# Projecting v with the tokens as the stationary side, and gathering it back from DRAM for neighbourhood attention

**Profile.** How to read it: one execution, slowest core, us unless ns; L and a number is a source line. 1 busy time by engine, 2 the same in 40 slices (tenths; PEclk the granted TensorE clock), 3 DMA queues, 4 the chain that set the end, 5 groups by cost and what they waited for, 6 DMA issues and landing times.

```text
span 1716.7 us, 21256 instructions
## 1 busy us (share of the span) xinstructions
PE 1665.7 (97%) x8029; PEld 1325.3 (77%) x8029; DVE 861.0 (50%) x1255; ACT 541.6 (32%) x934; POOL 312.5 (18%) x263
## 2 busy tenths in 40 slices
PE   5899999999999999799999999999999999999999
PEld 2568888866667887688888888888888888788787
DVE  3714886068775457845354444535444533433533
ACT  3412332178873035512221221222122222222221
POOL 0301221078735556400000000000000000100101
PEclk8999999999999999999999999999999999999999
DMA  9660104064113022012112121211211554364462
GB/s 379 251 240 27 37 25 80 13 145 81 44 44 135 26 110 110 31 56 67 61 43 86 49 67 55 77 52 43 86 52 40 194 220 142 137 245 147 137 241 100
DMA packets 114891, 179.14 MB, mean 104 GB/s; under 512 B 22167, under 2 KB 62321, under 8 KB 111497
## 3 DMA queue, kind: packets, MB, share of 16 engines
q1 hardware_dynamic: 112969, 175.08, 30.4%
q10 hardware_dynamic: 1728, 3.15, 0.5%
q0 software_dynamic: 128, 0.02, 0.0%
HBM read 145.18 MB, written 33.05 MB: 104 GB/s over the span
## 4 chain that ended last, share of the span: by engine, by line
PE 74%; DVE 2%; issue 1%; DMA 1%; ACT 1%; POOL 0%; SPq 0%; DVEq 0%; POOLq 0%
PE banks L101 21%; PE banks L103 21%; PE banks L102 21%; PE banks L997 2%; PE banks L1027 2%; PE banks L1333 2%; PE banks L1006 2%; DMA f_raw<-ff_rows 1%; PE banks L1014 1%; PE banks L983 1%; POOL h_lo L1993 0%; PE banks L2052 0%; DVE t_raw L1924 0%; PE banks L1316 0%; DVE f_lo L1788 0%
## 5 line engine op out<-in xcount | busy, mean ns | idle before, releaser
L1788 DVE TENSOR_TENSOR f_lo<-f_raw,f_hi 128x2048 fp32r<-128x2048 f32 x66 | 115.3, 1788 | 214.9 <-ACT f_hi L1638 214.9
L101 PE MATMUL banks<-f_hi 128*128 128x512 f32 x528 | 205.7, 390 | 5.7 <-DVE ff_scratch L1960 5.7
L101 PE MATMUL banks<-h_hi,wff_hi 128*128 128x512 f32 x528 | 206.2, 391 | 0.1
L103 PE MATMUL banks<-h_hi,wff_lo 128*128 128x512 f32 x528 | 205.5, 389 | 0.0
L103 PE MATMUL banks<-f_hi,f_lo 128*128 128x512 f32 x528 | 205.4, 389 | 0.0
L102 PE MATMUL banks<-f_lo,f_hi 128*128 128x512 f32 x528 | 205.4, 389 | 0.0
L102 PE MATMUL banks<-h_lo,wff_hi 128*128 128x512 f32 x528 | 205.4, 389 | 0.0
L2003 POOL TENSOR_TENSOR x_back<-x_back,ff_scratch 128x512 f32<-128x512 f32 x18 | 24.6, 1393 | 973.2 <-DVE ff_scratch L1960 973.1
L101 PE MATMUL banks<-h_hi,win_hi 128*128 128x512 f32 x384 | 153.2, 399 | 5.9 <-POOL h_lo L361 4.9
L102 PE MATMUL banks<-h_lo,win_hi 128*128 128x512 f32 x384 | 149.8, 390 | 0.0
L103 PE MATMUL banks<-h_hi,win_lo 128*128 128x512 f32 x384 | 149.8, 390 | 0.0
(11 more groups left out here) (229 smaller groups left out, 3109.8 us busy)
## 6 DMA issues: line engine op xcount, KB each, us to landing
f_raw<-in_w_down SPq DMA_DIRECT2D x66, 512.0 KB, 4.7
f_raw<-ff_rows SPq DMA_DIRECT2D x33, 512.0 KB, 6.1
ada_rest<-in_w_ada SPq DMA_DIRECT2D x16, 1024.0 KB, 7.5
wff_raw<-in_w_gate SPq DMA_DIRECT2D x11, 1024.0 KB, 5.3
wff_raw<-in_w_up SPq DMA_DIRECT2D x11, 1024.0 KB, 5.3
ff_rows<-ff_act_late SPq DMA_DIRECT2D x44, 256.0 KB, 2.0
ada<-in_w_ada SPq DMA_DIRECT2D x8, 1024.0 KB, 16.3
win_raw<-in_w_in SPq DMA_DIRECT2D x16, 512.0 KB, 4.1
```

What stands on the lines that cost most here:

```text
L101: pe.matmul(out, lhs[0], rhs[0], start=start, stop=False)
L103: return pe.matmul(out, lhs[1], rhs[0], start=False, stop=stop)
L1788: dve.tensor_tensor(f2_lo[:, part, cols], f2_raw[:, part, cols], f2_hi[:, part, cols].bitcast(F32), ALU.subtract).then_inc(f2_ready, 1)
```

**Old kernel.**

| | before |
|---|---|
| median of 3 runs | 1717.99 us (1716.57 to 1720.53) |
| profiled execution, own time | 1718.5 us |
| its span in the profile | 1716.7 us |
| TensorE matmul busy | 1665.7 us (97%) |
| VectorE / ScalarE / GpSimd busy | 861.0 / 541.6 / 312.5 us |
| mean granted TensorE clock | 0.993 |
| DMA | 179.14 MB, mean 104 GB/s |

**Reference program.**

```python
h = rmsnorm(x, g_attn) * (1 + scale1) + shift1        # 1536 tokens (512 + 1024) x 1024
z = h @ w_in                                          # 1024 x 2048: u | q | k | v, 512 each
q, k = rmsnorm(q, g_q), rmsnorm(k, g_k)               # per head of 64
# neighbourhood attention, 8 heads, tokens in rows of 64, window 8 rows x 16 columns
s = einsum('bqhd,brqkhd->bqhrk', q, k_window) * scale + bias
p = softmax(s);  a = einsum('bqhrk,brqkhd->bqhd', p, v_window)
f = fourier_mix(u, w_fmix)
x = x + gate1 * (concat(rmsnorm(f), rmsnorm(a)) @ w_o)
x = x + gate2 * swiglu(rmsnorm(x) * (1 + scale2) + shift2)
```

**Change tried.** v is projected per tile of 128 tokens: h is stationary and the 512 columns of the v weight move. The twelve results, token by feature, go to a DRAM tensor; attention loads them back by column block, so that the keys of a block lie on the partitions. The weights of v come in two pieces, split in four parts during the last k pair. The gathers on GpSimd, the transposes and the copies out of PSUM are gone. Two loads of the Fourier stage and one of the output projection wait for `pv_done` instead of the removed semaphores.

```diff
+    v_stage = at("v_stage", [128, 2, CH], F32, W + 4096)
+    wv_hi = [at("wv_hi", [128, 6, CH], F32R, X_AT + 49152), at("wv_hi_last", [128, 2, CH], F32R, W)]
...
@@ opening, SyncE
-            with sp.Fori(3, J_QK + 1) as j:
-                load_next(j)
+            load_next(3)
+            load_next(4)
+            sp.wait_ge(gate_stored, 64)
+            sp.wait_ge(ada_used, PIECES)
+            sp.dma_start(wv_raw[0][:], w_in[0:768, 3 * D_FOURIER:].rearrange("(k p) n -> p k n", p=128)).then_inc(wv_in, 16)
+            load_next(5)
+            sp.wait_ge(z_summed, 6 * (J_QK - 1) + 3)
+            sp.dma_start(wv_raw[1][:], w_in[768:D, 3 * D_FOURIER:].rearrange("(k p) n -> p k n", p=128)).then_inc(w_in_s[0], 16)
...
-            load_next(J_QK + 1)
...
+        def split_v_hi(act, m):
+            if m < 3:
+                act.wait_ge(wv_in, 16)
+            else:
+                act.wait_ge(w_in_s[0], 16 * J_QK)
+                act.wait_ge(z_summed, 6 * (J_QK - 1) + 3)
+            act.activation(wv_part(wv_hi, m), wv_part(wv_raw, m), ACT.Copy).then_inc(w_hi_s, 1)
+
+        def split_v_lo(dve, m):
+            dve.wait_ge(w_hi_s, 2 * J_QK + m + 1)
+            dve.tensor_tensor(wv_part(wv_lo, m), wv_part(wv_raw, m), wv_part(wv_hi, m).bitcast(F32), ALU.subtract).then_inc(w_ready, 1)
...
@@ opening, ScalarE
+            def store_v(t):
+                n = 6 * J_QK + t
+                act.wait_ge(z_summed, n + 1)
+                after(act, v_stored[t % 2], 16 * (t // 2))
+                act.activation(v_stage[:, t % 2], banks[:, t % 6], ACT.Copy).then_inc(bank_free, 1)
+                act.wait_ge(bank_free, n + 1)
+                act.dma_start(v_rows[128 * t:128 * t + 128, :], v_stage[:, t % 2]).then_inc(v_stored[t % 2], 16)
...
-                    if i % 3 == 2 and more:
+                    if i % 3 == 2 and isinstance(j, int) and j == J_QK - 1:
+                        for m in (2 * (i // 3), 2 * (i // 3) + 1):
+                            split_v_hi(act, m)
+                    elif i % 3 == 2:
                         split_hi(act, j + 1, i // 3)
...
-            for j in range(J_QK, J_V):
-                pair(j, "v", j + 1 < J_V)
+            for t in range(TT):
+                store_v(t)
+                if t == 0:
+                    norm_root(J_QK - 1, 5)
@@ opening, VectorE
             def splits(j, i):
-                if i % 3 == 2:
+                if i % 3 == 2 and isinstance(j, int) and j == J_QK - 1:
+                    for m in (2 * (i // 3), 2 * (i // 3) + 1):
+                        split_v_lo(dve, m)
+                elif i % 3 == 2:
                     split_lo(dve, j + 1, i // 3)
...
@@ opening, TensorE
-            for j in (J_QK, J_QK + 1):
-                for i in range(6):
-                    tile(j, i)
-                    before(head_sums, j, i)
+            for t in range(TT):
+                pe.wait_ge(bank_free, 6 * (J_QK - 1) + t + 1)
+                for k in range(KT):
+                    if t == 0 and k % 2 == 0:
+                        pe.wait_ge(w_ready, 2 * J_QK + k // 2 + 1)
+                    part = 0 if k < 6 else 1
+                    last = mm3(pe, banks[:, t % 6], [h[:, k, 128 * t:128 * t + 128] for h in (h_hi, h_lo)],
+                               [w[part][:, k - 6 * part] for w in (wv_hi, wv_lo)], k == 0, k == KT - 1)
+                last.then_inc(z_summed, 1)
+                if t == 0:
+                    head_sums(J_QK - 1, 5)
@@ attention, SyncE
+        def load_v(p, rest):
+
+            first, tiles = (2, 4) if rest else (0, 2)
+            for b in range(NB):
+                at_token = T_PROMPT * rest + KEY_COL[b]
+                for i in range(tiles):
+                    src = bass.AP(v_rows.tensor, (at_token + 4 * GRID_W * i) * D_FOURIER + 128 * p,
+                                  [[GRID_W * D_FOURIER, 4], [D_FOURIER, KCOLS], [1, 128]])
+                    sp.dma_start(v_tok[p][:, NVT * b + first + i], src).then_inc(v_in[p][rest], 16)
+        for s in range(2):
+            sp.wait_ge(v_stored[s], 32)
+        load_v(0, 0)
+        for s in range(2):
+            sp.wait_ge(v_stored[s], 8 * TT)
+        load_v(0, 1)
         for b in range(NB // 2, NB):
             sp.dma_start(mask[1][:, b - NB // 2], masks[:, MASK_COLS * b:MASK_COLS * b + MASK_COLS]
                          ).then_inc(mask_in[b], 16)
...
             load_bias(sp, rpb_pad, bias[p % 2], bias_in[p % 2], p)
+            load_v(p, 0)
+            load_v(p, 1)
             if p == 1:
                 for r, cols in enumerate((slice(0, T_PROMPT), slice(T_PROMPT, T))):
                     sp.dma_start(kept.u[:, :, cols], kept.u_scratch[:, cols].rearrange("(g p) t -> p g t", p=128)
...
@@ attention, GpSimd
-        stage_v(0)
...
-            if u % (2 * NCH) == 1 and u // (2 * NCH) + 1 < BLOCKS:
-                stage_v(u // (2 * NCH) + 1)
@@ attention, ScalarE and VectorE
-            m = block_at(s, 2)
-            if m is not None:
-                values_ready(m)
...
-            m = block_at(s, 1)
-            if m is not None:
-                values_ready(m)
@@ attention, TensorE
             if c == 0:
-                pe.wait_ge(v_act, NB * p + b + 1)
-                pe.wait_ge(v_dve, NB * p + b + 1)
+                pe.wait_ge(v_in[p][0], 16 * NB * (NVT if p else 2))
+            elif p == 0 and c == 1 and b == 0:
+                pe.wait_ge(v_in[0][1], 16 * NB * 4)
...
-                                     v_tok[:, b * NVT + V_TILE0[c] + j, 64 * hh:64 * hh + 64],
+                                     v_tok[p][:, b * NVT + V_TILE0[c] + j, 64 * hh:64 * hh + 64],
...
-        turn_v(0, 0)
-        turn_v(0, 1)
...
-            for part in range(2):
-                m = block_at(s, 2 - part)
-                if m is not None:
-                    turn_v(m, part)
@@ Fourier stage and second half, SyncE
-        sp.wait_ge(kept.v_staged, 2 * NB)
+        sp.wait_ge(kept.pv_done, NB * NCH)
...
-        sp.wait_ge(kept.v_staged, FT * NB)
+        sp.wait_ge(kept.pv_done, 2 * NB * NCH)
...
-        sp.wait_ge(kept.v_turned, 2 * FT * NB)
+        sp.wait_ge(kept.pv_done, PAIRS_A)
```

More of the change, by code:

```diff
@@ L150, in layer @@
         kept.u_stored = [sem(f"u_stored{s}") for s in range(2)]
+        kept.v_rows, kept.v_stored = nc.dram_tensor("v_rows", (T, D_FOURIER), F32).ap(), [sem(f"v_stored{s}") for s in range(2)]
         kept.w1_in = [sem(f"w1_in{s}") for s in range(2)]
@@ L162, in layer @@
         opening(nc, at, sem, banks, kept)
-        kept.qk_done, kept.v_staged, kept.v_turned = sem("qk_done"), sem("v_staged"), sem("v_turned")
+        kept.qk_done, kept.pv_done = sem("qk_done"), sem("pv_done")
         kept.o_done, kept.scored, kept.scale_copied = sem("o_done"), sem("scored"), sem("scale_copied")
@@ L220, in opening @@
     x = at("x_first", [128, TT, D], F32, X_AT)
-    kept.z = z = at("z", [128, 3 * FT * T], F32, X_AT)
+    kept.z = z = at("z", [128, 2 * FT * T], F32, X_AT)
     w1_hi = at("win1_hi", [128, 2, KT, 128], F32R, X_AT)
@@ L236, in opening @@
     dump_act = at("dump_act", [128, D], F32, W + 20480)
+    v_stage = at("v_stage", [128, 2, CH], F32, W + 4096)
+    wv_hi = [at("wv_hi", [128, 6, CH], F32R, X_AT + 49152), at("wv_hi_last", [128, 2, CH], F32R, W)]
+    wv_lo = [at("wv_lo", [128, 6, CH], F32R, X_AT + 61440), at("wv_lo_last", [128, 2, CH], F32R, WIN_RAW_AT)]
+    wv_raw = [at("wv_raw", [128, 6, CH], F32, X_AT + 61440), at("wv_raw_last", [128, 2, CH], F32, WIN_RAW_AT)]
     w_lo = at("win_lo", [128, 2, KT, 128], F32R, WIN_RAW_AT)
@@ L256, in opening @@
     z_summed, bank_free = kept.summed, sem("z_bank_free")
-    u_stored = kept.u_stored
+    u_stored, v_rows, v_stored, wv_in = kept.u_stored, kept.v_rows, kept.v_stored, sem("wv_in")
     sq_hi_s, sq_lo_s = sem("sq_hi_s"), sem("sq_lo_s")
     ss_summed, rms_ready, rinv_ready, qk_normed = sem("ss_summed"), sem("rms_ready"), sem("rinv_ready"), sem("qk_normed")
-    J_U, J_K, J_QK, J_V = FT // 2, FT, 3 * FT // 2, 2 * FT
+    J_U, J_K, J_QK = FT // 2, FT, 3 * FT // 2
     PIECES = 2 * KT
@@ L402, in split_lo, with wv_part @@
                 dve.tensor_tensor(w_lo[:, s], w_raw[:, s], w_hi[:, s].bitcast(F32), ALU.subtract).then_inc(w_ready, 1)
+        def wv_part(w, m):
+            return w[0][:, 2 * m:2 * m + 2] if m < 3 else w[1][:]
+        def split_v_hi(act, m):
[8 more added lines that the diff above has]
+            dve.tensor_tensor(wv_part(wv_lo, m), wv_part(wv_raw, m), wv_part(wv_hi, m).bitcast(F32), ALU.subtract).then_inc(w_ready, 1)
         def before(do, j, i):
@@ L456, in evacuate @@
                 act.wait_ge(z_summed, 6 * j + i + 1)
[L457 to L464, removed]
+                n = 6 * (j - J_U) + i
+                act.activation(ordered(z_at(j, s, c), kind), tokenwise(banks[:, i], kind), ACT.Copy)
+                after(act, sq_lo_s, n - 1)
+                act.activation(ordered(sq[:, i % 2], kind), tokenwise(banks[:, i], kind), ACT.Square
```

(43 more changed lines are left out.)

**Outcome.** New time over old: 1.0169, so slower.

The changed kernel takes 1748.45 us (median of 5 runs, 1744.26 to 1749.45) against 1717.96 us before: a ratio of 1.0169, 95% interval 1.0154 to 1.0185, so it is 30.5 us slower by the medians and 29.0 by the ratio. Its profiled execution has a span of 1747.6 us against 1716.7.

The account below looks back on a forecast made before the run. TensorE was taken to bound the v projection and attention. Gains of 9 us (transposes) and 1 us (start) against 4.2 (pause), 2 (clock) and 1 (gathers): -10 + 7.2 = about -3 us, so 1715.0 us, between 1709 and 1721.

Parts of the forecast that it names:

- the gathers of v "should land just in time": Attention's loads of v back from DRAM: claimed to arrive just in time, charged at 1 us.
- The rival that I named: At attention's start, full DMA engines delay values or the folds' u by some 8 us: 1723 us; chance of slower 0.14.
- The pause in the first v tile: First tile of the v projection: TensorE stands 4.2 us, waiting for weight parts split behind the last norm.
- the lower clock after it: After the first v tile's pause, TensorE gets 0.50 of its clock for some us, priced at 2 us.
- The transposes: In attention, 96 transposes of v leave TensorE: 13 us on the path, of which 9 us are kept as gain.
- the shorter start: At attention's start, gather, transposes and copies no longer go ahead of the first values: 1 us gained.

**Why the prediction was wrong.**

I forecast 1715.0 us; the kernel took 1748.45, by the medians 30.5 us more than before instead of 3 less.

**The step that failed: the gathers of v "should land just in time", priced at 1 us.** They cost about 27 us, and this is the main cause of the result. I had looked at what is moved (3 MB in pieces of 512 B for the first two feature tiles) and at whether the DMA engines have room for it, and gave no sum for the 1 us. What sets the time is how the transfers are issued. All loads of attention go through SyncE's queue in order, and each gather of 24 transfers holds it for 17 to 19 us, where u was issued 8.5 us into attention before. TensorE stands for 3.2 and 8.5 us for the first values, and for 14.3 us while VectorE waits for u, which is issued at 399 us in place of 355. With 8 larger transfers per feature tile, the same bytes and the same pieces, the kernel took 1721.4 us, 3.2 us more than the kernel before beside it. That run, and the others below that write a gather in another form, read other tokens than the window's, so attention gets the wrong values of v; a gather of the right tokens in such a form was not built.

**Two causes of like size make up these 27 us: some 12 us the shape of a transfer, some 15 us the number of transfers.** Each run is taken against the kernel before beside it: 30.5 us above it as changed, 18.1 us with another shape, 3.2 us with fewer transfers as well. As to the shape, a tile is read as 4 stretches of 32 rows, and such transfers ran at a steady 86 GB/s with a DMA busy share of 0.2 to 0.3. At that rate 64 KB take 0.76 us, and the 24 issues of the first gather are 0.72 us apart (17.37 us in all): the queue goes at the pace of the few engines that work. Read as one stretch of 128 rows, with 24 transfers as before, the kernel took 1734.9 us. With 4 stretches that nearly touch it took 1748.2 us, so the distance in DRAM is not the reason. The Trainium skill, page "DMA: Bandwidth & Descriptors", section "Why a DMA increments its semaphore by 16 and not by 1", states that a transfer runs on the largest number of engines, up to 16, that divides the outermost size (other than 1) of both its sides, which are 4 and 128 here. The trace agrees: four or five packets are in flight at nearly every moment of the first gather. As to the number, with 128 rows outermost the engines are less than half busy, and the queue is still held for 13 us, 0.54 us per transfer; one third as many transfers, two to four times as large, took the kernel from 1734.9 to 1721.4 us. The Trainium skill, page "DMA: Bandwidth & Descriptors", section "Rules for kernel authors", advises to coalesce many small transfers into one large one, and says that under 64 KB one pays mostly overhead. The runs agree with the advice by these 15 us; the transfers here have 64 KB each, just at that bound.

**The rival that I named had the right victims and the wrong mechanism.** I said that full DMA engines could delay the values or u by some 8 us, for 1723 us. Both were late, but behind a queue on which a quarter of the engines worked, not behind full engines, and the delays added up. Outside the gathers the engines were full (busy share 0.9 or more from 402 to 412 us), and the larger load of u took 14.6 us to land in place of 11.8; that it was issued 44 us later weighs far more. The pauses can't be avoided by order alone: with u loaded ahead of the gather for the second feature tile the pause moved from u to the values (10.0 us) and the time stayed at 1747.6 us.

**The pause in the first v tile was forecast rightly.** I had said 4.2 us for the parts of v's weight that are split behind a reciprocal of 3.35 us, and 2 us for the lower clock after it. TensorE stood for 3.9 us, the granted clock was 0.83 from 280 to 300 us, and the projection ended 6.5 us later. With the split moved ahead of the last norms both are gone, and the kernel took 1739.1 us (6 to 9 us less, by ratios or medians). That also rules out that products with h stationary are slower: TensorE starts 90 products in these 20 us, as before the change.

**The transposes were over-priced, the shorter start under-priced.** I counted 13 us of transposes on the path, kept 9, and 1 us for attention's start. With the gathers in 8 transfers, u loaded ahead of the gather and v's weight split early, all three together, the kernel took 1712.9 us, 5.3 us below the one before. In its trace the steps take 5.4 us less from the first to the last product with v, and the first comes 3.5 us earlier, 0.65 of them won ahead of attention. That this adds up to 8.9 us where I had 10 is luck: the two parts miss in opposite directions. Of the 13 us more than half turn into other waits. Without folds, three steps take 7.18 us in place of 7.71; with them the 0.85 us of transposes per block shrink to 0.2 (7.52 in place of 7.71), because TensorE then waits for the softmax weights to be copied, behind the folds on VectorE (0.40 us ahead of the product at 482.96 us). Some 4 of the 8.9 us are lost again in later stages of the profiled executions. Short stretches at the lower clock appear there that the one profile before does not have; their cause is open, and that the change brings them is not shown.

**The pauses cost twice.** After those of 3.9, 8.5 and 14.3 us TensorE resumes at the lower of its two clock levels, 1.2 GHz: the product behind the 8.5 us pause takes 1.55 us, the same one 0.88 before the change, and behind the 3.9 us pause products start 0.43 us apart, 0.23 at full clock. From the product behind the 8.5 us pause to the second one after it 7.4 us pass, and 4.9 us between products of the same sizes a little later, so this pause cost 2.4 us more than its length. The granted clock was 0.50 from 404 to 420 us, most of which is the 14.3 us pause.

**What to carry to other kernels.**

Before a transfer is added to a queue, count its issues and look at what stands behind it: 24 transfers of 64 KB held a queue for 13 to 19 us here, and everything issued later in it, needed or not, was late by that much. Write a transfer so that its outermost size spreads over all DMA engines, and fold several tiles into one; a busy share that stays flat at a quarter was the sign here that it didn't. When work leaves the engine that bounds a stage, ask which wait it was hiding: more than half of the transposes' time came back as waits for the next engine.

**What the runs showed of the hardware.**

- The same 1.5 MB in pieces of 512 B ran at 86 GB/s as 24 transfers of 4 stretches, at about 130 GB/s as 24 transfers of one stretch, and at 220 to 340 GB/s as 8 transfers, with 4.7, 7.6 and 15.8 packets in flight.
- A transfer holds the issuing queue longer when the engines are behind: the 24 issues took 17.4 us with little else under way, and 25.4 us when 3 MB of u had been issued just ahead of them; 8 transfers of the same 1.5 MB took 4.5 us and 12.5 us in such places.
